# A two-layer trunk with routed experts: outputs of the experts added into the stream in memory, gathers issued three blocks ahead, and the pooling mixer begun behind one token tile

## The chip, the cores and the metric

One NeuronCore of a Trainium2 chip runs the whole program. The metric is the device time of one execution in microseconds (us), the median over several runs; the profile comes from one more execution.

## What is computed

The stream is 1024 tokens of 1024 channels in float32. Cut to what matters:

```python
for layer in range(2):
    if layer == 1:
        k, v, F = shared_kv(h, kv_norm, w_k, w_v, w_f, b_f)
    hn = rmsnorm(h, mix_norm[layer])
    h = h + (pool_mixer(hn, ...) if layer == 0 else forgetting_attention(hn, w_q, w_o, k, v, F))
    hn = rmsnorm(h, ffn_norm[layer])
    h = h + hierarchical_moe(hn, ...)
return rmsnorm(h, final_norm)
```

`pool_mixer` takes, for each of four groups of 256 channels, the mean over a trailing window (2, 4, 8 or 16 tokens) minus the token, and multiplies it by a 256x256 matrix and a scale. `hierarchical_moe` picks one of four groups and then two of its four experts for each token; an expert is a gated MLP with 256 inner channels, and its output is weighted by the token's gate before it is added to the stream.

## The kernel before

Tokens lie in T = 8 tiles of 128 (P) rows. Every product of float32 operands is made from a high part (ScalarE rounds a copy to fp32r) and a low part (VectorE subtracts the high part), with three matmuls each (`three`, L406 to L410).

**Start (L598 and on, L770 and on, L955 to L961, L1336 to L1377, L1658 and on).** SP loads x tile by tile and, behind tile 2, the pooling weights. GpSimd builds constants, among them the `band` matrices that carry the windows, and reports once, at the end (`consts`). VectorE scales the bands, normalises tile 0, scales the pooling weights; ScalarE squares all eight tiles of x for the norm and then rounds the pooling weights into `w_hi`. For each tile TensorE makes the pooled difference (`pooled`, L1670, L1673), the product with the mixer weights, a transposition of the normalised tile before (`router_turn`) and the router's logits of the one before that. The normalised tile `xn` has two buffers, which SP writes to `xn_d` in memory (L540).

**Routing (dve_moe, L1141 and on).** VectorE ranks the chosen experts; tokens get places in blocks of 128 rows, each block with rows of one expert. Up to 31 blocks (`BLOCKS`) are possible and at least 16 (`LEAST`); the number of live ones, the expert of each and whether its weights are new are read from a small table (`tab_i`), and `blocks` (L445 and on) runs a body for live blocks and counts semaphores for the rest. `pos_i` holds each token's two rows.

**Blocks (pe_moe, act_moe, dve_moe, pool_moe, sp_moe).** For a block TensorE multiplies the gate and up weights (`gate_up`, two halves), transposes the activation of the block before (`aT`), transposes the gathered rows of the next (`xT`), and makes the down product of the block before. Order in a body: gate_up half 0, aT(b-1), xT(b+1), gate_up half 1, down(b-1). Weights have three raw buffers, loaded three blocks ahead by SP; rows have two (`xg`), gathered by GpSimd with an indirect DMA (L733, L743) once the buffer's last turn is done. ScalarE copies a block's output from PSUM to `y` (L876), two buffers; SP stores it to `y_d` (L554), which is first filled with ones where it may stay unwritten (L628).

**After the blocks.** GpSimd gathers each token's two rows from `y_d` (`gather_y`, L762 and on, four buffers), VectorE adds them with their weights `wt` to the stream in SBUF (L1323) and reports `y_added`. After layer 0 SP then saves the stream to `h_d` (L637), ScalarE squares it and makes `xhat` (L984, L990), TensorE transposes it and begins the value products (`v_tile`). After layer 1 the same sums are followed by square, inverse root and the final product, and SP writes `out` (L704).

## Time and profile before

| what | us |
|---|---|
| median of three runs (1419.99 to 1429.77) | 1420.62 |
| profiled execution, its own time | 1419.38 |
| its span | 1417.5 |
| TensorE busy with matmuls | 1212.5 (86%) |
| VectorE busy | 786.0 (55%) |
| ScalarE busy | 679.5 (48%) |
| GpSimd busy | 206.9 (15%) |
| DMA: 281.88 MB moved | 199 GB/s over the span |

All durations below are from the profiled execution, with 0 at the start of its span. PE is TensorE's matmuls, DVE VectorE, ACT ScalarE, POOL GpSimd; SPq is the queue of SyncE, on which most DMAs are issued. The stages lie about as follows: mixer and router to 107, routing to 136, blocks of layer 0 from 136 to 372, sums 372 to 411, projections to 730, attention to 968, its output and the router to 1106, routing to 1130, blocks of layer 1 to 1364, sums and output to 1417.

### The profile page before, as it was taken

The page shows a single profiled execution, that of the slowest core. Times are in us where ns is not written, and L with a number is a line of the kernel's source. Part 1 is how long each engine was busy: PE and PEld are TensorE (multiplying, and loading weights), DVE is VectorE, ACT ScalarE, POOL GpSimd, SP SyncE. Part 2 cuts the span into 40 slices and gives each one's busy share as a digit, 9 for nine tenths or more (in the row PEclk, how much of TensorE's full clock was granted, in tenths as well). Part 3 has the DMA queues.
Part 4 walks back from the last instruction along what each step waited for, and adds up shares of the span by engine and source line. Part 5 has one row for each costly group of instructions (what it writes and reads, how often), then busy time and mean ns, then how long its engine had stood idle before and what let it go on. Part 6 is the DMA issues. An engine that isn't in the chain of part 4 may idle for free.

```text
span 1417.5 us, 24484 instructions
## 1 busy us (share of the span) xinstructions
PE 1212.5 (86%) x7434; PEld 1053.9 (74%) x7434; DVE 786.0 (55%) x1096; ACT 679.5 (48%) x1078; POOL 206.9 (15%) x362
## 2 busy tenths in 40 slices
PE   3894999999468999999989999998999599999930
PEld 3894787878356998787878888888999488787720
DVE  4447765776274323222168888885313767665827
ACT  3231766766364322212167777774104267666712
POOL 4001211111261130000000010100001111111026
PEclk9897999999769999999999999999999799999975
DMA  8812987986492264454675444432402199798837
GB/s 285 273 56 97 384 292 282 392 332 231 166 363 90 64 197 119 131 151 148 153 207 142 135 137 129 132 109 75 152 1 105 63 361 349 255 339 309 331 148 270
DMA packets 114951, 281.88 MB, mean 199 GB/s; under 512 B 15216, under 2 KB 48624, under 8 KB 114800
## 3 DMA queue, kind: packets, MB, share of 16 engines
q1 hardware_dynamic: 100576, 229.41, 47.6%
q0 software_dynamic: 14080, 50.34, 10.3%
q8 instruction: 46, 0.75, 0.2%
q14 instruction: 105, 0.86, 0.2%
q10 hardware_dynamic: 144, 0.52, 0.1%
HBM read 268.69 MB, written 74.45 MB: 242 GB/s over the span
## 4 chain that ended last, share of the span: by engine, by line
PE 70%; issue 7%; DMA 7%; DVE 6%; ACT 4%; POOL 3%; SPq 2%; POOLq 0%; ACTq 0%; DVEq 0%
PE ps L408 17%; PE ps L410 16%; PE ps L409 16%; PE ps L1545 5%; PE ps L1787 3%; PE ps L1803 2%; PE ps L1774 2%; DMA xn_d<-xn 2%; PE ps L1804 2%; PE ps L1775 2%; POOL yg L766 2%; PE ps L1561 2%; PE ps L1812 1%; DVE w_lo L385 1%; DMA k<-k_d 1%
## 5 line engine op out<-in xcount | busy, mean ns | idle before, releaser
L385 DVE TENSOR_TENSOR w_lo<-raw,w_hi 128x2048 fp32r<-128x2048 f32 x70 | 159.6, 2288 | 50.0 <-ACT w_hi L382 47.5
L408 PE MATMUL ps<-w_hi,xT_hi 128*128 128x512 f32 x368 | 152.0, 413 | 10.0 <-DVE w_lo L385 7.8
L410 PE MATMUL ps<-w_hi,xT_lo 128*128 128x512 f32 x368 | 145.5, 395 | 0.0
L409 PE MATMUL ps<-w_lo,xT_hi 128*128 128x512 f32 x368 | 144.2, 392 | 0.0
L382 ACT ACTIVATE w_hi<-raw 128x2048 fp32r<-128x2048 f32 x66 | 125.9, 1914 | 24.5 <-PE ps L410 23.5
L1454 DVE TENSOR_REDUCE neg_max<-ps 128x1 f32<-128x1024 f32 (+7 forms) x128 | 96.5, 755 | 35.4 <-PE ps L1776 23.0
L1078 ACT ACTIVATE group_hi<-ps 128x512 fp32r<-128x512 f32 (+2 forms) x192 | 87.6, 491 | 57.1 <-PE ps L1787 53.1
L1462 DVE TENSOR_TENSOR group_lo<-ps,group_hi 128x512 fp32r<-128x512 f32 (+2 forms) x192 | 100.2, 550 | 15.3 <-ACT group_hi L1078 13.8
L408 PE MATMUL ps<-hT_hi,w_hi 128*128 128x512 f32 x256 | 100.2, 391 | 2.1 <-issue 2.1
L409 PE MATMUL ps<-hT_lo,w_hi 128*128 128x512 f32 x256 | 99.7, 389 | 0.0
L410 PE MATMUL ps<-hT_hi,w_lo 128*128 128x512 f32 x256 | 99.7, 389 | 0.0
L1066 ACT ACTIVATE probs<-ps,neg_max 128x1024 f32<-128x1024 f32 (+7 forms) x128 | 95.8, 748 | 7.4 <-DVE neg_max L1454 7.2
L408 PEld LDWEIGHTS ps<-w_hi,xT_hi 128*128 128x128 f32 x368 | 69.7, 190 | 34.0 <-issue 20.1
L1803 PE MATMUL ps<-group_hi,v_head 128*128 128x256 f32 x320 | 87.2, 302 | 2.1 <-DVE group_lo L1462 1.4
L1441 DVE SCALAR_TENSOR_TENSOR kq_stage<-ps,kq_stage 128x512 fp32r<-128x512 f32 x32 | 22.1, 689 | 115.6 <-ACT kq_stage L1050 115.6
L1787 PE MATMUL ps<-ident,probs 128*128 128x128 f32 x576 | 84.7, 274 | 0.3 <-DVE group_lo L1462 0.3
L1050 ACT ACTIVATE kq_stage<-ps 128x512 fp32r<-128x512 f32 x32 | 19.1, 598 | 136.6 <-PE ps L410 136.6
L835 POOL TENSOR_TENSOR o_tok<-o_pair 128x256 f32<-128x256 f32 x32 | 23.5, 735 | 416.6 <-DVE o_pair L1469 416.6
L385 DVE TENSOR_TENSOR w_lo<-raw_third,w_hi 128x2048 fp32r<-128x2048 f32 x30 | 68.6, 2288 | 28.3 <-ACT w_hi L382 28.3
L1264 DVE TENSOR_TENSOR xT_lo<-ps,xT_hi 128x1024 fp32r<-128x1024 f32 x48 | 58.8, 1224 | 41.1 <-ACT xT_hi L864 41.0
L410 PEld LDWEIGHTS ps<-w_hi,xT_lo 128*128 128x128 f32 x368 | 69.5, 189 | 15.8
L408 PE MATMUL ps<-w_hi,aT_hi 128*128 128x512 f32 x184 | 72.9, 396 | 9.3 <-DVEq L479 6.2
(240 smaller groups left out, 3179.5 us busy)
## 6 DMA issues: line engine op xcount, KB each, us to landing
raw<-in_w_gate SPq DMA_DIRECT2D x72, 512.0 KB
raw<-in_w_up SPq DMA_DIRECT2D x72, 512.0 KB
raw<-in_w_down SPq DMA_DIRECT2D x72, 512.0 KB
y_d<-y SPq DMA_DIRECT2D x46, 512.0 KB, 9.2
raw_third<-in_w_gate SPq DMA_DIRECT2D x32, 512.0 KB
raw_third<-in_w_up SPq DMA_DIRECT2D x32, 512.0 KB
raw_third<-in_w_down SPq DMA_DIRECT2D x32, 512.0 KB
xn_d<-xn SPq DMA_DIRECT2D x16, 512.0 KB, 2.6
```

What stands on the lines that cost most here:

```text
L382: act.activation(w_hi[:, s, :], raw_at(s, which, L), ACT.Copy).then_inc(hi_done[s], 1)
L385: dve.tensor_tensor(w_lo[:, s, :], src, w_hi[:, s, :].bitcast(F32), ALU.subtract).then_inc(lo_done[s], 1)
L408: pe.matmul(o, a_hi, b_hi, start=first, stop=False)
L409: pe.matmul(o, a_hi, b_lo, start=False, stop=False)
L410: return pe.matmul(o, a_lo, b_hi, start=False, stop=last)
L1066: act.activation(probs[:, u, 0:n], banks(2 * u, 2)[:, 0:n], ACT.Exp, bias=neg_max[:, q:q + 1], accum_out=row_sum[:, hpar, 1 - t % 4 // 2, ...
L1078: act.activation(dst, turned, ACT.Copy).then_inc(pT_hi_done, 1)
L1454: dve.tensor_reduce(neg_max[:, q:q + 1], banks(2 * u, 2)[:, 0:(ORDER[i] + 1) * P], AX.X, ALU.max, negate=True).then_inc(max_done, 1)
L1462: dve.tensor_tensor(dst, turned, high.bitcast(F32), ALU.subtract).then_inc(pT_lo_done, 1)
L1545: ins = pe.transpose(dst[:, k * P:(k + 1) * P], src[:, k:n * P:n], ident[:, :])
L1787: ins = pe.transpose(turned[:, j, :], probs[:, i % 2, k * P:(k + 1) * P], ident[:, :])
L1803: pe.matmul(o, v_head[hpar][:, j, :], group_hi[g][:, j, c:256], start=(j == 0), stop=False)
```

## The change

**Outputs of the experts.** The token weights are turned into weights by slot: VectorE splits `wt` into three bfloat16 parts and spreads them over the blocks (`slot_tables`), TensorE sums them with the one-hot `slot_of` in 16 small matmuls behind gate_up of block 0 (`weigh_slots`), VectorE adds the parts (`slot_weights`). ScalarE's copy of a block's output scales by them. GpSimd then adds the 128 rows to their tokens' rows of `h_d` with an indirect DMA that accumulates (`scatter`), each after the one before has landed; slots without a token read row S of `xn_d` and add to rows S and up of `h_d`. SP saves the stream to `h_d` tile by tile beside `xn_d`, and loads it back after all blocks (`y_all`). `y_d`, its clearing, its stores and `gather_y` are gone. `slot_of` now lies in the place of the stream's first tiles, and the first raw chunk of `w_v` in that of tiles 2 and 3, loaded during the blocks.

**Gathers.** GpSimd's body for block b issues the gather of block b+3, and gathers 0 to 2 stand ahead of the reading of the table; the buffers are still two.

**After the blocks.** After layer 0, `xhat` is made by VectorE, and the value tiles follow two tiles behind the turns instead of three. After layer 1 the eight results have a buffer each.

**Start.** The pooling weights are loaded behind tile 0 of x and are scaled, rounded and split in two halves; GpSimd builds ident and the bands first and reports each band; ScalarE squares tile 0 alone before it rounds the weights and tile 0's difference; TensorE turns ident 30 times ahead of, and 8 times behind, the first pooled difference.

The diff, cut to its core:

```diff
@@ sp_moe
             sp.dma_start(xn_d[t * P:(t + 1) * P, :], m["xn"][:, t % 2, :]).then_inc(xn_out[t % 2], 16)
+            sp.dma_start(h_d[t * P:(t + 1) * P, :], (h0, h1)[L][:, t, :]).then_inc(h_moved[t], 16)
...
-        def store_y(b, par):
-            sp.wait_ge(y_act, L * BLOCKS + b + 1)
-            sp.dma_start(y_d[bass.ds(b * P, P), :], m["y"][:, par, :]).then_inc(y_out[par], 16)
...
         for b in range(1, 3):
             load_block(b, (b, 0))
-        sp.wait_ge(y_cleared, 16)
+        if L == 0:
+            proj_load(sp, 0)
@@ sync
-            if t == 2:
+            if t == 0:
                 pw = pool_w[0].rearrange("g (c p) d -> p g c d", p=P)
...
-                sp.dma_start(y_d[LEAST * P:, :].rearrange("(p b) (c n) -> p (b c) n", p=P, n=P),
-                             bc(ones[:, :].unsqueeze(1), [P, (BLOCKS - LEAST) * D // P, P])).then_inc(y_cleared, 16)
+                sp.dma_start(xn_d[S:S + 1, :].rearrange("o (c n) -> (o c) n", n=P), ones[0:K, :])\
+                  .then_inc(spare_rows, 16)
+                sp.dma_start(h_d[S:S + P, :].rearrange("p (c n) -> p c n", n=P),
+                             bc(ones[:, :].unsqueeze(1), [P, K, P])).then_inc(spare_rows, 16)
...
-            proj_load(sp, 0)
+            sp.wait_ge(y_all, 1)
             for t in range(T):
-                sp.wait_ge(y_added, t + 1)
-                sp.dma_start(h_d[t * P:(t + 1) * P, :], h0[:, t, :]).then_inc(h_moved[t], 16)
-                if t in (3, 5, 7):
-                    proj_load(sp, (t - 1) // 2)
+                if t == 2:
+                    sp.wait_ge(lo_done[PROJ[0][0]], PROJ[0][1] + 1)
+                sp.dma_start(h0[:, t, :], h_d[t * P:(t + 1) * P, :]).then_inc(h_moved[t], 16)
+            for i in range(1, 4):
+                proj_load(sp, i)
...
+        sp.wait_ge(y_all, 2)
+        for t in range(T):
+            sp.dma_start(h1[:, t, :], h_d[t * P:(t + 1) * P, :]).then_inc(h_moved[t], 16)
@@ pool_moe
+        def scatter(b, par):
+            pool.wait_ge(y_act, L * BLOCKS + b + 1)
+            if not isinstance(b, int) or b >= 1:
+                pool.wait_ge(y_out[L][1 - par], 8 * (b + par))
+            pool.tensor_copy(idx_to[:, par:par + 1], m["to_i"][:, bass.ds(b, 1)]).then_inc(idx_to_done[L], 1)
+            pool.wait_ge(idx_to_done[L], b + 1)
+            pool.tensor_tensor(idle[:, 1:2], halfneg[:, 0:1], halfneg[:, 0:1], ALU.add)
+            pool.indirect_dma_start(
+                out=h_d[:, :], out_offset=bass.IndirectOffsetOnAxis(ap=idx_to[:, par:par + 1].bitcast(U32), axis=0),
+                in_=m["y"][:, par, :], in_offset=None, compute_op=ALU.add,
+            ).then_inc(y_out[L][par], 16)
+
         def body(b, par, place, first, last):
-            if not last:
-                gather(b + 1, 1 - par)
+            if not isinstance(b, int) or b + 3 < BLOCKS:
+                gather(b + 3, 1 - par)
+            if first:
+                pool.wait_ge(to_done, L + 1)
+                for t in range(T):
+                    pool.wait_ge(h_moved[t], 32 + 48 * L)
+            else:
+                scatter(b - 1, 1 - par)
...
-        gather(0, 0)
+        for b in range(3):
+            gather(b, b % 2)
@@ act_moe, y_copy
             if not isinstance(b, int) or b >= 2:
-                act.wait_ge(y_out[par], y_count(L, b, par))
-            act.activation(m["y"][:, par, :], banks(5, 2), ACT.Copy).then_inc(y_act, 1)
+                act.wait_ge(y_out[L][par], 8 * (b - par))
+            if isinstance(b, int) and b == 0:
+                act.wait_ge(ws_done, L + 1)
+            act.activation(m["y"][:, par, :], banks(5, 2), ACT.Copy, scale=m["ws"][:, bass.ds(b, 1)]).then_inc(y_act, 1)
@@ dve_moe
+        def slot_weights():
+            dve.wait_ge(ws_ps, L + 1)
+            parts = [ps[:, 7, z * NB:(z + 1) * NB] for z in range(3)]
+            do(dve.tensor_copy(m["ws"][:, :], parts[0]))
+            do(dve.tensor_tensor(m["ws"][:, :], m["ws"][:, :], parts[1], ALU.add))
+            dve.tensor_tensor(m["ws"][:, :], m["ws"][:, :], parts[2], ALU.add).then_inc(ws_done, 1)
...
-        for t in range(T):
-            dve.wait_ge(y_back[t % 4], 64 * L + 32 * (t // 4 + 1))
-            for j in range(2):
-                ins = dve.scalar_tensor_tensor(out=h[:, t, :], in0=yg[t % 4][:, j, :],
-                                               scalar=wt[:, j, t:t + 1], in1=h[:, t, :],
-                                               op0=ALU.mult, op1=ALU.add)
```

Three places of the order in which the engines hold their instructions. ScalarE at the start of the program, before (`pool_x` is the square of a tile of x, whose sum over a row is the norm; `dT_hi` the rounded pooled difference, `junk` the square for the router's norm, `rT` its turned tile):

```order
L955 DMA scale_bc<-in_pool_scale 128x1024
L959 ACT_TABLE_LOAD
L959 ACTIVATE pool_x,sumsq<-h_74 128x1024 x8
L961 ACTIVATE w_hi<-raw 128x2048
L966 ACTIVATE dT_hi<-ps 128x1024 x2
L945 ACTIVATE junk_96,sumsq<-h_74 128x1024
```

and now:

```order
L984 DMA scale_bc<-in_pool_scale 128x1024
L988 ACT_TABLE_LOAD
L988 ACTIVATE pool_x,sumsq<-h_75 128x1024
L993 ACTIVATE w_hi<-raw 128x1024
L998 ACTIVATE dT_hi<-ps 128x1024
L993 ACTIVATE w_hi<-raw 128x1024
L988 ACTIVATE pool_x,sumsq<-h_75 128x1024 x7
L1005 ACTIVATE dT_hi<-ps 128x1024
```

One square stands ahead of the weights instead of eight, and the other seven stand between the first tile's difference and the second's. GpSimd at the first blocks of a layer, before (`xg` are the gathered rows):

```order
L733 DMA xg_100<-xn_d,tok_i_117 128x1024
L445 TENSOR_LOAD tab_i_118
L445 ISA x2
L739 COPY idx_now<-tok_i_117 128x1
L742 TENSOR_TENSOR idle<-halfneg 128x1
L743 DMA xg_100<-xn_d,idx_now 128x1024
L739 COPY idx_now<-tok_i_117 128x1
```

and now, from the reading of the table (`TENSOR_LOAD`) on; two more gathers stand ahead of it:

```order
L457 TENSOR_LOAD tab_i_122
L457 ISA x2
L745 COPY idx_now<-tok_i_121 128x1
L748 TENSOR_TENSOR idle<-halfneg 128x1
L749 DMA xg_97<-xn_d,idx_now 128x1024
L745 COPY idx_now<-tok_i_121 128x1
L748 TENSOR_TENSOR idle<-halfneg 128x1
L749 DMA xg_97<-xn_d,idx_now 128x1024
L758 COPY idx_to<-to_i_120 128x1
L760 TENSOR_TENSOR idle<-halfneg 128x1
L761 DMA h_d<-y_103,idx_to 1152x1024
L745 COPY idx_now<-tok_i_121 128x1
```

GpSimd's queue now holds a scatter between two gathers. SP behind the blocks of layer 0, before:

```order
L554 DMA y_d<-y_104 128x1024
L453 UNCONDITIONAL_BRANCH
L455 UNCONDITIONAL_BRANCH
L350 DMA raw<-in_w_v 128x4x256 x2
L637 DMA h_d<-h_74 128x1024 x4
L350 DMA raw<-in_w_v 128x4x256 x2
L637 DMA h_d<-h_74 128x1024 x2
L350 DMA raw<-in_w_v 128x4x256 x2
L637 DMA h_d<-h_74 128x1024 x2
L350 DMA raw<-in_w_v 128x4x256 x2
```

and now:

```order
L465 COMPARE_AND_BRANCH
L465 UNCONDITIONAL_BRANCH
L641 DMA h_75<-h_d 128x1024 x8
L361 DMA raw<-in_w_v 128x4x256 x6
L646 DMA q_d<-ones 16x8x128 x2
```

The eight tiles of the stream come in from memory ahead of the value weights, where they went out between them.

## Rows read from the trace of the kernel before

**Rows 1.** Timeline of the start: start us, us, engine, line, what.

```profile
6.07 1.06 ACT L959 ACTIVATE pool_x<-h 128x1024 f32<-128x1024 f32 x1 [3.56 <-DMA h<-in_x]
...
8.95 0.23 DVE L1337 CAST ident_bf<-ident 128x128 bf16<-128x128 f32 x1 [8.95 <-POOL band L817]
...
14.42 1.28 DVE L1353 SCALAR_TENSOR_TENSOR pool_x<-h,inv,gain_bc 128x1024 f32<-128x1024 f32 x1
...
21.01 1.89 ACT L961 ACTIVATE w_hi<-raw 128x2048 fp32r<-128x2048 f32 x1
...
26.41 0.58 PE L408 MATMUL ps<-w_hi,dT_hi 128*128 128x256 f32 x1 [6.82 <-DVE dT_lo L1369]
```

**Rows 2.** Chain of waits in order of time: start us, us, what.

```profile
39.26 24.40 DMA xn_d<-xn
...
78.83 0.97 PE ps L1545 x8
...
87.93 0.97 PE ps L1545 x8
...
183.32 1.12 PE ps L1545 x10
192.66 1.12 PE ps L1545 x10
```

**Rows 3.** Busy us by stretch: PE, PEld, DVE, ACT, POOL; TensorE clock, DMA share, GB/s.

```profile
26.00:32.00 6.00, 5.58 (x32) 5.59 (x33) 0.95 (x2) 0.00 (x0) 0.00 (x0) 0.62 0.94 312
...
64.00:68.00 4.00, 2.91 (x14) 2.91 (x15) 4.00 (x4) 1.64 (x3) 0.48 (x2) 0.59 0.33 134
...
136.00:234.00 98.00, 92.16 (x434) 75.80 (x434) 60.31 (x46) 59.29 (x55) 16.80 (x32) 0.97 0.90 329
...
272.00:372.00 100.00, 94.87 (x458) 77.91 (x456) 57.19 (x48) 58.24 (x59) 11.07 (x24) 1.00 0.69 254
1130.00:1268.00 138.00, 136.62 (x663) 112.40 (x662) 89.12 (x70) 88.48 (x84) 21.22 (x46) 1.00 0.89 327
```

**Rows 4.** DMA issues: KB each, median us from issue to landing.

```profile
y_d<-y SPq DMA_DIRECT2D x46, 512.0 KB, 9.2
...
xn_d<-xn SPq DMA_DIRECT2D x16, 512.0 KB, 2.6
...
y_d<-ones SPq DMA_DIRECT2D x1, 7680.0 KB, 34.2
...
h<-h_d SPq DMA_DIRECT2D x8, 512.0 KB, 3.2
...
xg<-xn_d,idx_now POOLq DMA_INDIRECT x46, 8.0
...
xg<-xn_d,tok_i POOLq DMA_INDIRECT x2, 4.7
```

**Rows 5.** TensorE's timeline at the blocks' start and the first value tile.

```profile
124.95 0.61 PE L1579 MATMUL ps<-tok_of,slot_of 128*128 128x64 bf16 x8 [6.60 <-DVE slot_of L1222]
...
136.76 0.47 PE L408 MATMUL ps<-w_hi,xT_hi 128*128 128x512 f32 x1 [0.92 <-DVE xT_lo L1264]
...
144.11 1.97 PE L1545 MATMUL ps<-ident,xg 128*128 128x128 f32 x8 [4.36 <-DMA xg<-xn_d,idx_now]
...
151.32 0.50 PE L408 MATMUL ps<-w_hi,xT_hi 128*128 128x512 f32 x1 [0.59 <-DVE w_lo L385]
...
411.24 0.56 PE L408 MATMUL ps<-w_hi,hT_hi 128*128 128x256 f32 x1
```

**Rows 6.** Timeline and chain at the last y copies, and the first final sum.

```profile
370.48 1.02 ACT L876 ACTIVATE y<-ps 128x1024 f32<-128x1024 f32 x1 [3.68 <-PE ps L410]
...
1362.49 1.03 ACT y L876
...
1378.32 5.12 DVE L1323 SCALAR_TENSOR_TENSOR h<-yg,wt,h 128x1024 f32<-128x1024 f32 x4 [20.63 <-DMA yg<-y_d,pos_i]
```

**Rows 7.** GB/s in 40 slices of the stretch 136 to 234.

```profile
GB/s 246 380 365 420 423 411 406 406 410 400 405 410 415 406 410 299 171 251 219 257 393 284 298 283 222 237 266 221 400 396 393 35 244 234 252 334 354 356 416 418
```

More of the change, by code:

```diff
@@ L113, in trunk @@
     idx_now = small("idx_now", [P, 2], I32)
-    idle = small("idle", [P, 1])
+    idx_to = small("idx_to", [P, 2], I32)
+    idle = small("idle", [P, 3])
     limit = nc.sbuf_usable_end
@@ L315, in trunk @@
     fin_done = sem("fin_done")
-    out_done = [sem(f"out_done{q}") for q in range(4)]
+    out_done = sem("out_done")
     M_MOE0 = (1, 0, 0)
@@ L558, in body @@
                 load_block(b + 3, later(place, 3))
-            if not first:
-                store_y(b - 1, 1 - par)
         def no_load(b, par, place, last):
@@ L594, in proj_load @@
         src = w.rearrange("(p k) n -> p k n", k=K)[:, :, c * 256:(c + 1) * 256]
+        if i == 0:
+            for t in range(2, 4):
+                sp.wait_ge(h_moved[t], 32)
+            return load(sp, wv_raw[:, :], loaded[s][m % 2], [src[:, 0:4, :], src[:, 4:8, :]])
         sp.wait_ge(lo_done[s], m if i < 3 else m - 1)
@@ L746, in gather @@
             ).then_inc(gathered[L][par], 16)
-        def body(b, par, place, first, last):
-            if not last:
-                gather(b + 1, 1 - par)
-        def skip(b, par, place, last):
-            if not last:
-                count(pool, ((idx_done, idle_done), 1))
-        gather(0, 0)
-        blocks(pool, L, body, skip, skip, lambda b, place: count(pool, ((idx_done, idle_done), 2)), lambda: None)
-        pool.wait_ge(y_out[0], 16 * 16 * (L + 1))
-        pool.wait_ge(y_out[1], 16 * 15 * (L + 1))
@@ new lines, in no_gather, with flush @@
+        def no_gather(b):
+            if not isinstance(b, int) or b + 3 < BLOCKS:
+                count(pool, ((idx_done, idle_done), 1))
+        def flush(b, par, place, last):
+            scatter(b - 1, 1 - par)
+            if not isinstance(b, int) or b + 1 < BLOCKS:
+                pool.wait_ge(gathered[L][1 - par], 8 * (b + par) + 16)
+            if not isinstance(b, int) or b + 2 < BLOCKS:
+                pool.wait_ge(gathered[L][par], 8 * (b + 2 - par) + 16)
+            all_out(b - 1, 1 - par)
+            no_gather(b)
@@ L773, in pool_moe, with finish, skip_two @@
+        def finish():
+            scatter(BLOCKS - 1, 0)
+            all_out(BLOCKS - 1, 0)
+        def skip_two(b, place):
+            for q in range(2):
+                no_gather(b + q)
+        for b in range(3):
+            gather(b, b % 2)
+        blocks(pool, L, body, flush, lambda b, par, place, last: no_gather(b), skip_two, finish)
         for t in range(T):
-            if t + 4 < T:
-                gather_y(t + 4)
             rsqrt_tile(pool, t)
@@ L1045, in _ @@
             elif n == 0:
-                for t in range(4, T):
-                    act.wait_ge(h_moved[t], 32)
                 act.wait_ge(xhat_done, T)
@@ L1315, in dve_moe @@
         xT_lo_(0, 0)
+        slot_tables()
         blocks(dve, L, body, flush, skip,
@@ L1371, in _, with pool_w_lo_ @@
                .then_inc(dT_lo_done, 1)
+        def pool_w_lo_(half):
+            c = slice(half * CH // 2, (half + 1) * CH // 2)
+            return dve.tensor_tensor(w_lo[:, 0, c], raw[:, 0, c], w_hi[:, 0, c].bitcast(F32), ALU.subtract)
+        dve.wait_ge(pool_w_hi, 1)
+        pool_w_lo_(0).then_inc(pool_w_lo, 1)
+        dT_lo_(0)
+        dve.wait_ge(hi_done[0], 1)
+        pool_w_lo_(1).then_inc(lo_done[0], 1)
+        normed(1)
+        for t in range(T):
+            if t >= 1:
+                dT_lo_(t)
             if t >= 1:
@@ L1619, in down, with weigh_slots @@
             ins.then_inc(used[2], 1)
+        def weigh_slots():
+            pe.wait_ge(wt_done, L + 1)
+            for j in range(2 * T):
+                ins = pe.matmul(ps[:, 7, 0:3 * NB], m["slot_of"][:, j, :],
+                                m["wt_of"][:, j, :, :].rearrange("p z n -> p (z n)"),
+                                start=(j == 0), stop=(j == 2 * T - 1))
+            ins.then_inc(ws_ps, 1)
         def body(b, par, place, first, last):
@@ L1659, in _ @@
     def _(pe):
-        pe.wait_ge(consts, 2)
+        pe.wait_ge(bands, 1)
+        for _ in range(30):
+            pe.transpose(ps[:, 6, 0:P], ident[:, :], ident[:, :])
+        pe.wait_ge(band_done, 1)
         def pooled(t):
@@ L1712, in v_tile @@
             ins.then_inc(v_ps, 1)
-        for t in range(T + 3):
+        for t in range(T + 2):
             if t < T:
```

301 lines of the change are left out of this document (155 added, 146 removed).

## The prediction

> **What bounds the kernel now.** I read the busy times by stage first, then the chain of waits, then the timeline around the places that the change touches, and last the DMA issues with their times to landing. In the stages by expert blocks [rows 3] the reader is to see TensorE busy for nearly the whole stretch (92.16 of 98 us, 94.87 of 100, 136.62 of 138) at a granted clock of 0.97 to 1.00: one block costs what lies between two turns of gathered rows, 192.66 - 183.32 = 9.34 us [rows 2], and there are 23 blocks a layer (46 stores of y over two layers [rows 4]). The same rows show the 16 DMA engines 0.89 to 0.90 busy in two of these stretches, at 327 to 329 GB/s, and 0.69 in the third; the GB/s row [rows 7] shows slices at 400 to 423, which I take as the ceiling. So blocks are bound by TensorE with the DMA engines close behind. Outside the blocks TensorE waits: its first product with the mixer weights comes at 26.41 [rows 1], at 144.11 it has waited 4.36 us for a gather, and between the last y copy of the first layer (370.48) and the first value tile (411.24) lie 41 us, with turns of tiles in them and no product; after the last y copy of the second layer (1362.49) the span still runs to 1417.5 [rows 5, 6].
>
> **The sum** is made against the profiled execution, 1419.38 us (span 1417.5 and 1.9 around it), 1.2 us under the median of the three runs.
>
> **Part A, the mixer's start: -19 us.** Before, ScalarE squares all eight tiles (the last ends as w_hi begins, 21.01) before it splits the pooling weights, and VectorE cannot normalise tile 0 until 14.42, behind the bands [rows 1]. After, the bands need neither the other constants nor each other. Tile 0 has landed at 6.07; the pooling weights now stand right behind it in SP's queue. I put VectorE's band work (four windows between 8.95 and 14.42 before, 1.3 us each and more; now each starts as GpSimd delivers it) at 3.7 to 8.9, normalising to 10.2 (1.28 by the row), the pooled matmuls to 12.2 (30 added transposes stand ahead of them and 8 behind), dT_hi at 13.5, dT_lo at 15.1. The first mixer matmul moves from 26.41 to about 15.2: -11. Of the following squares seven now stand ahead of dT_hi of tile 1 (7 x 1.3 us from 14.6, to 23.7); this costs about 1.5 us, which the first mixer product gives back: it ran at granted clock 0.62 in 26 to 32 [rows 3]. Tile 2 then stands 13 us earlier. The rest comes from memory traffic. The chain of waits has one transfer of 24.40 us from 39.26, a store of xn [rows 2], where such a store takes 2.6; beside it runs the clearing of y_d, 7,680 KB that land after 34.2 us [rows 4]. That stalls normalising and TensorE, and 64 to 68 shows 2.91 busy of 4 at clock 0.59 [rows 3]. Against an even 9.1 us a tile (87.93 - 78.83 [rows 2]) I count 6 us lost there. y_d is gone; 512 KB of spare rows are written in its place, and 8 stores of h are added to a stretch that is otherwise idle for DMA. -13 - 6 = -19. Bounds: -12 (clock stays low, the loads of x behind the pooling weights come late) and -22.
>
> **Part B, the first layer's blocks: -0.5 us.** Three terms. (1) Gather 1 is issued behind gather 0 instead of behind the reading of the tables and the weight loads. TensorE's 4.36 us of waiting at 144.11, and the low clock after it, go: from 136.76 the second block starts at 151.32 [rows 5] where two halves of 2.8 us, one turn and its splitting would let it start near 143.2. -8; 0 if the weights of block 1 are late in its place. (2) TensorE gets 16 small matmuls a layer for the weights by slot; eight like them took 0.61 us [rows 5], so 1.5. VectorE's seven added small operations and the 1536-wide product ahead of the blocks (some 3.5 us by their sizes) lie in its wait for turn 1, three more behind the splitting of block 0. (3) Every block's store of y becomes a read, an add and a write of 512 KB, and this is the unknown. Unloaded, a gather of that size takes 4.7 us to land and a store 2.6; among the weight loads they take 8.0 and 9.2 [rows 4]. The new operation is a gather's descriptor work with two reads: from below it costs what the loaded gather costs, 8.0 us; from above, two such in a row, 16. I take the gather plus one more 512 KB at the rate that the loading added (8.0 - 4.7 = 3.3), so 11. Each waits for the last to land and needs some 0.7 us of index copy and issue ahead, so the row of them runs at 11.7 us while the weights are loading and at about 6.7 otherwise, against 9.4 for a block. The two y buffers hold some 6 us of lag, and 7 of 23 blocks load no weights and give 2.7 us back each: 15 x 2.3 - 7 x 2.7 - 6 = 10 at this price, 0 at 9.5 us; I take +6. The DMA engines themselves: 0.90 x 98 + 0.89 x 38 + 0.69 x 100 = 191 us busy [rows 3] (0.89 for 234 to 272 as in its neighbours), plus 23 x 0.52 MB / 0.41 = 29: 220 of 236, still inside. B = -8 + 1.5 + 6 = -0.5; from -8 to +45.
>
> The gather queue is held by the new wait: in GpSimd's order a scatter of block b-1 stands between the gathers for b+3 and b+4, so whatever holds the scatter holds the gather. A gather now has two blocks (19 us) and takes 8; it is hidden until a scatter is late by more than 9.
>
> The row shows that a gather takes 4.7 us unloaded and 8.0 under load [rows 4]. The Trainium skill ("DMA: Bandwidth & Descriptors", section Anatomy of one DMA) has about 2.0 us plus the bytes over 436 GB/s for such a DMA, an estimate of 3.2 us for 512 KB and 4.4 us for 1 MB; by it no scatter would ever be late and 6 us a layer would leave the sum. The trace has 1.5 us more than this even unloaded and does not agree. The same page (section Rules for kernel authors) says that an accumulating DMA reads its destination and writes it later; by that the two reads would be there, as the 11 us have them; no row here shows one.
>
> **Part C, between the layers: -15 us.** Today y copies end at 371.5, the store and SP's counting through the skipped blocks release the gathers of y, and tile 0's value product starts at 411.24 [rows 5, 6]. After: the scatter of the last block waits for the one before it (copied 5 us earlier; to about 374), lands near 380, then SP loads h back (3.2 us [rows 4] for the first, then one each 1.3 us by 512 KB / 410 GB/s). Square, inverse root, VectorE's x-hat, transposes and the split of tile 0 take some 7 us, and the value product waits for the turn of tile 2, whose place in memory holds raw w_v until VectorE has split it (near 384): it starts at about 396. 411 - 396 = 15. Bounds -10 and -22. The remaining loads of w_v come behind the eight tiles; their cover is the first value pass (some 30 us).
>
> **Part D, the second layer's blocks: +7.5 us.** No gather was waited for there (136.62 of 138 busy [rows 3]), so only 1.5 + 6. From +1.5 to +40.
>
> **Part E, the tail: -20 us.** From the last y copy (done 1363.5) the first sum starts at 1378.32 and eight rounds of gather, two sums, square, root and product run one behind the other in the 39 us that are left [rows 6]. After: scatter landed about 1370.5, eight loads (2.6 + 4.19 MB / 410 GB/s = 12.8) to 1383.7, with the products of VectorE (1.3 each) inside; the eight stores queue behind the loads and take another 10.2 and 2.6: 1396.5 instead of 1417. -20; bounds -12 and -24.
>
> Sum: -19 - 0.5 - 15 + 7.5 - 20 = -47. 1419.4 - 47 = 1372, and 1 more for the median: **1373 us**.
>
> **Rivals.**
> *Scatters wholly hidden.* For it: the DMA engines are at 0.69 for 100 us, and 8.0 us under load is below 9.4. Against: two reads. Both terms of 6 go: 1361.
> *DMA engines saturate.* If the add costs them three passes (2 x 29 = 58 us more a layer), 191 + 58 = 249 against 236: +13 a layer on top of mine, and the late weights cost about as much again at bursts: 1373 + 2 x 18 = 1409.
> *The row of scatters becomes the bound, and the kernel gets slower.* Place: GpSimd's wait for the scatter before, then ScalarE's y copy waiting two blocks back. If one takes 13 us to land even when weights have slowed with it, a block costs 13.7 instead of 9.4: 23 x 4.3 = 99 us a layer, 198 in all, less the 60 of A, C, E and the gather: about 1555. It decides from the point at which 46 blocks lose 60 us, 1.3 each: a landing of 10.0 us on average over loaded and unloaded blocks. For it: a y store takes 9.2 under load. Against: unloaded operations take 2.6 and 4.7, and slower blocks unload the queues.
> *The change doesn't do what it says* (mixer still behind all squares): A shrinks to -6, 1386. The listing of ScalarE speaks against it.
>
> **How the numbers follow.** Forecast as summed 0.52; scatters hidden 0.24; saturation 0.10; only A or C failing 0.05; scatter chain as bound 0.09. A measurement of this kernel tells apart about 1%, 14 us. Faster by over 1% (under 1406): 0.52 + 0.24 + 0.05 + a third of 0.10, less some for the forecast's own spread: 0.83. Within 1%: 0.08. Slower: 0.09. The range leaves out half of the scatter chain's and saturation's upper parts and little below: 1343 (hidden scatters with the better bounds of C, A, E) to 1412.
>
> **What would show it.** Mixer: first product near 15 and no xn store over 4 us. Blocks: median landing of the scatter-add between 8 and 13 us, turns still 9.3 to 9.6 us apart where no weights load, TensorE's idle time ahead of down products ended by y copies. Between layers: value product near 25 us after the last y copy instead of 40. Tail: 33 us from the last y copy to the end instead of 54. I am wrong if ScalarE's y copy waits for the scatter in most blocks, or if the turn of x waits for gathers.

## The result, and the profile after

| | before | after |
|---|---|---|
| device time, median | 1421.26 us (1419.99 to 1429.77, 4 runs) | 1400.93 us (1396.68 to 1413.45, 4 runs) |
| profiled execution; its span | 1419.38; 1417.5 | 1400.16; 1398.3 |
| ratio, 95% interval | | 0.9855 [0.9821, 0.9889] |

The kernel became faster by 20 us, 1.4%. The forecast was 1373, with a gain of 47 us: 1400.9 lies inside its range, and the gain is less than half of the forecast's. Here and below, ratios, their intervals and the median in run 6 leave out executions more than 1.5% above the fastest of the same kernel. The page after, its busy row of TensorE and the chain that ended last by engine and by line:

```profile
PE 1225.6 (88%) x7504; PEld 1064.1 (76%) x7504; DVE 760.2 (54%) x1095; ACT 675.0 (48%) x1071; POOL 336.0 (24%) x482
...
PE 55%; DMA 22%; issue 8%; DVE 4%; POOL 4%; ACT 4%; SPq 2%; POOLq 1%; DVEq 0%; ACTq 0%
DMA h_d<-y,idx_to 19%; PE ps L420 12%; PE ps L422 11%; PE ps L421 11%; PE ps L1860 3%; PE ps L1601 3%; PE ps L1876 2%; PE ps L1847 2%; PE ps L1877 2%; PE ps L1848 2%; PE ps L1617 2%; POOL idx_to L758 2%; DMA xg<-xn_d,idx_now 1%; PE ps L1739 1%; PE ps L1885 1%
```

The new transfer, the scatter, heads the chain by line with 19% of the span. The DMA issues, beside [rows 4]:

```profile
h<-h_d SPq DMA_DIRECT2D x24, 512.0 KB, 4.4
xn_d<-xn SPq DMA_DIRECT2D x16, 512.0 KB, 2.7
...
xg<-xn_d,idx_now POOLq DMA_INDIRECT x50, 9.3
h_d<-y,idx_to POOLq DMA_INDIRECT x46, 9.1
xg<-xn_d,tok_i POOLq DMA_INDIRECT x2, 4.6
```

Four marks cut both spans into the forecast's five parts. They are the rows of [rows 5, 6] before, and these after (timeline of TensorE and ScalarE; the row at 127.96 is no mark but the first turn of gathered rows that had to wait):

```profile
120.52 0.47 PE L420 MATMUL ps<-w_hi,xT_hi 128*128 128x512 f32 x1 [1.17 <-DVE xT_lo L1314]
...
127.96 1.97 PE L1601 MATMUL ps<-ident,xg 128*128 128x128 f32 x8 [4.47 <-DMA xg<-xn_d,idx_now]
...
368.02 1.11 ACT L910 ACTIVATE y<-ps,ws 128x1024 f32<-128x1024 f32 x1 [4.05 <-PE ps L422]
...
394.20 0.56 PE L420 MATMUL ps<-w_hi,hT_hi 128*128 128x256 f32 x1
...
1362.65 1.11 ACT L910 ACTIVATE y<-ps,ws 128x1024 f32<-128x1024 f32 x1 [7.15 <-PE ps L422]
```

| part | before | after | change | forecast |
|---|---|---|---|---|
| A, to the first gate product (136.76; 120.52) | 136.76 | 120.52 | -16.2 | -19 |
| B, from there to the last y copy of layer 0 | 233.72 | 247.50 | +13.8 | -0.5 |
| C, from there to the first value product | 40.76 | 26.18 | -14.6 | -15 |
| D, from there to the last y copy of layer 1 (attention with it) | 951.25 | 968.45 | +17.2 | +7.5 |
| E, from there to the end of the span | 55.01 | 35.65 | -19.4 | -20 |
| sum | 1417.5 | 1398.3 | -19.2 | -47 |

A, C and E came nearly as forecast: 50 of 54 us. The blocks gave 31 of them back, where 7 were forecast. The chain of waits from 150 to 366 us shows where (start us, us, what; its shares by line ahead):

```profile
by line: DMA h_d<-y,idx_to 85.6%; issue 7.3%; POOL idx_to L758 6.0%; POOL idle L760 1.9%; POOLq L460 0.6%; POOLq L758 0.3%; POOLq L472 0.2%; POOLq L737 0.1%; POOLq L481 0.1%; POOLq L368 0.1%; POOLq L745 0.1%; POOLq L746 0.1%; POOLq L757 0.0
...
213.91 11.15 DMA h_d<-y,idx_to
...
225.21 1.54 POOL idx_to L758
...
227.18 9.48 DMA h_d<-y,idx_to
...
237.89 1.72 issue
239.61 8.99 DMA h_d<-y,idx_to
...
248.75 1.63 POOL idx_to L758
...
250.81 6.08 DMA h_d<-y,idx_to
```

(A "turn" is TensorE's transposition of one block's gathered rows; "landing" is the moment at which a DMA's data has arrived.) For 216 us the chain runs through one scatter after another and hardly touches TensorE. The 23 scatters of layer 0 are issued from 150.2 to 371.9, 10.08 us apart; those of layer 1 10.53 apart. A turn of TensorE before was 9.34 [rows 2]. Between a landing and the next issue lie 0.9 to 3.0 us here (1.8 in the mean of seven), not the 0.7 of the forecast.

What waits behind is seen in GpSimd's timeline, then TensorE's, at one block:

```profile
239.61 1.61 POOL L761 DMA_INDIRECT h_d<-y,idx_to  x1 [0.15 <-issue]
...
241.85 1.01 POOL L749 DMA_INDIRECT xg<-xn_d,idx_now  x1
248.75 1.63 POOL L758 COPY idx_to<-to_i 128x1 int32 x1 [5.89 <-DMA h_d<-y,idx_to]
```

```profile
239.25 0.94 PE L1601 MATMUL ps<-ident,xg 128*128 128x128 f32 x6 [1.10 <-DMA xg<-xn_d,idx_now]
...
251.10 1.16 PE L1601 MATMUL ps<-ident,xg 128*128 128x128 f32 x8 [2.02 <-DMA xg<-xn_d,idx_now]
```

The gather stands behind the scatter in GpSimd's queue. It goes out at 241.85 for a turn that could have begun at 249.1 and begins at 251.10. The forecast gave it two blocks of time; it had one, and landed in 9.3 us. By the waits over the whole program, GpSimd stood 189.1 us for the scatter before, 40 times, and TensorE 22.2 us for gathers, 14 times:

```profile
POOL idx_to L758 <- DMA h_d<-y,idx_to: 189.1, 40, 8.6
...
PE ps L1601 <- DMA xg<-xn_d,idx_now: 22.2, 14, 4.5
```

TensorE's waits for gathers in the blocks of layer 0, after and before:

```profile
PE ps L1601 <- DMA xg<-xn_d,idx_now: 13.3, 8, 4.5
```

```profile
PE ps L1545 <- DMA xg<-xn_d,idx_now: 4.4, 1, 4.4
```

These 8.9 us, and 3.8 us more of busy time (226.4 against 222.5), are most of part B's 13.8. Part D holds the projections and attention as well: up to the first gate product of layer 1 it took 719.4 us (718.5 before), from there to the last y copy 249.1 (232.8 before). Of these 16.3 us, 8.9 are waits for gathers (none but the first before), 3.5 more waits put down to issue, and 7.3 more busy time at a granted clock of 0.97 instead of 0.99; 3.5 us of waits for weights are gone.

The theory taken into the experiments (theory 1): the row of scatters binds the blocks, by landing and by what GpSimd does between two of them, and the held gathers pass it on to TensorE. Its rival: the DMA engines are saturated by the reads that the adding brings.

### The profile page after: what moved, and what is told of

Read it like the earlier page. It is cut to its first block, busy times and chain, and to the rows that moved or that the text cites. A ratio compares the mean times of both kernels' runs of the same rounds, so it can differ in the third digit from the quotient of the medians.

```text
span 1398.3 us, 24772 instructions
## 1 busy us (share of the span) xinstructions
PE 1225.6 (88%) x7504; PEld 1064.1 (76%) x7504; DVE 760.2 (54%) x1095; ACT 675.0 (48%) x1071; POOL 336.0 (24%) x482
## 4 chain that ended last, share of the span: by engine, by line
PE 55%; DMA 22%; issue 8%; DVE 4%; POOL 4%; ACT 4%; SPq 2%; POOLq 1%; DVEq 0%; ACTq 0%
DMA h_d<-y,idx_to 19%; PE ps L420 12%; PE ps L422 11%; PE ps L421 11%; PE ps L1860 3%; PE ps L1601 3%; PE ps L1876 2%; PE ps L1847 2%; PE ps L1877 2%; PE ps L1848 2%; PE ps L1617 2%; POOL idx_to L758 2%; DMA xg<-xn_d,idx_now 1%; PE ps L1739 1%; PE ps L1885 1%
## 5 line engine op out<-in xcount | busy, mean ns | idle before, releaser
L420 PE MATMUL ps<-w_hi,aT_hi 128*128 128x512 f32 x184 | 74.2, 403 | 12.8 <-issue 6.4
L761 POOL DMA_INDIRECT h_d<-y,idx_to x46 | 81.8, 1778 | 9.6 <-issue 8.8
```

The costliest lines, as they stand in the source:

```text
L420: pe.matmul(o, a_hi, b_hi, start=first, stop=False)
L761: pool.indirect_dma_start(out=h_d[:, :], out_offset=bass.IndirectOffsetOnAxis(ap=idx_to[:, par:par + 1].bitcast(U32), axis=0), in_=m["y"][ ...
```

## The experiments

Each kernel is the changed one with an edit, and "span" is that of its profiled execution (after: 1398.3). Executions of one kernel lie up to 17 us apart (1396.7 to 1413.5 for the changed one), and the stretch of projections and attention, which few of the edits touch, takes 714.3 to 722.7 in these profiles. So a difference of a few us between two profiles is not read by itself, and for layer 1 the blocks alone are given (249.1 in the changed kernel).

**1. A plain write for the add.**

```
-                in_=m["y"][:, par, :], in_offset=None, compute_op=ALU.add,
+                in_=m["y"][:, par, :], in_offset=None,
```

> The changed kernel with each scatter writing its 128 rows over the stream in memory instead of adding them: same rows, same bytes, same waits, so what is left out is the sum of the expert outputs (the sums onto the stream are wrong). The add's reading of the destination is gone. Theory 1, the row of scatters (each waits for the one before to land, and the gathers stand behind it in GpSimd's queue): the plain write lands faster than the 9.1 us median of the add by the missing read, some 2 us, the row's period falls from 10.6 us to below the turn of 9.4, the PE gaps behind DMA xg in the blocks (about 9 us in layer 0, 9 in layer 1) go, and the total falls by 12 to 20 us to 1381 to 1389. Theory 2, the DMA engines are saturated by the read of the destination: 30 MB of memory reads go away, the gathers (median 9.3 us) go back to the 8.0 us of before as well, and the total falls by the same or more, 15 to 25 us. Theory 3, the add costs no more than a write: landing stays at 9 us and the total within 4 us of 1401.

1375.77 us, ratio 0.966 [0.9617, 0.9703]. The scatter lands in 7.0 us; gathers in 8.2. With the reading of the destination gone, a scatter lands 2.1 us earlier. Part B falls from 247.5 to 236.2, the blocks of layer 1 to 245.4, in a profiled execution that was 8 us slower than the median. The total fell by 25 us, more than the 12 to 20 of theory 1, and the gathers went back to near 8.0, as theory 2 had it: this run doesn't tell the two apart.

**2. Two chains.**

```
-            if not isinstance(b, int) or b >= 1:
-                pool.wait_ge(y_out[L][1 - par], 8 * (b + par))
+            if not isinstance(b, int) or b >= 2:
+                pool.wait_ge(y_out[L][par], 8 * (b - par))
...
-                out=h_d[:, :], out_offset=bass...
+                out=(h_d, g_d)[par][:, :], out_offset=bass...
```

> The changed kernel with blocks of odd number adding into a second copy of the stream in memory, which is written beside the first (8 more stores of 512 KB per layer) and never read back: left out is half of the sum. Each scatter then waits for the one two back and no more for the one before; the adds themselves, their bytes and their reads of the destination stay. Theory 1, the row of scatters binds: the wait of GpSimd for a scatter's landing (about 5 us each, 189 us in all) nearly goes, gathers are issued in time, the gaps behind DMA xg go, and layer 0's blocks shorten by 9 to 14 us, layer 1's by 8 to 12; total 1377 to 1387 with some 1 to 3 us lost to the 8 more stores at the start. Theory 2, the DMA engines are saturated: same bytes, so landings grow from 9.1 us to 11 or more as two scatters share the engines, and the total stays within 4 us of 1401.

1389.73 us, 0.978 [0.9733, 0.9827]. With every add and its traffic still there, part B falls to 236.5, by 11.0; landings stay at 9.0 us. So in layer 0 it is the order, not the load of the engines: the rival falls there. The blocks of layer 1 did not gain (250.5), where theory 1 expected 8 to 12 us: there TensorE waits 3.7 us for gathers instead of 8.9, but 3.3 us more for issue and 2.6 for weights; see 8.

**3. Direct gathers.**

```
-            if isinstance(b, int) and b == 0:
+            if isinstance(b, int) and b < 3:
...
-                    in_offset=bass.IndirectOffsetOnAxis(ap=m["tok_i"][:, 0:1].bitcast(U32), axis=0),
+                    in_offset=bass.IndirectOffsetOnAxis(ap=m["tok_i"][:, b:b + 1].bitcast(U32), axis=0),
...
-                return count(pool, ((idx_done, idle_done), 1))
+                return count(pool, ((idx_done, idle_done), 3)) if b == 2 else None
```

> The changed kernel with gathers 0, 1 and 2 of each layer reading their row numbers straight from the table (no copy of the column, and one drain with one count behind all three instead of one behind gather 0). Theory 1, gather 1 is late (issued 118.4, landed 128 us) because GpSimd drains behind gather 0: it is then issued at about 113, lands at 121 to 122, turn 1 of layer 0 starts 5 to 7 us earlier (127.96 to about 122), and the same in layer 1 by 0 to 5; if the row of scatters behind binds anyway, part is given back. Total 4 to 10 us lower, 1391 to 1397. Rival, the landing of gather 1 is set by the load of the DMA engines with weights (queued behind them): issued earlier it lands no earlier, and the total stays within 2 us of 1401.

1396.23 us, 0.9836 [0.9785, 0.9888]. The wait of 4.47 us at turn 1 is gone (it comes at 123.52 instead of 127.96) and part B is 239.5, 8.0 less. But turn 5 comes only 1.2 us earlier (166.09 against 167.32): TensorE now waits for weights instead. Its waits for w_lo in layer 0's blocks, in this kernel and in the changed one:

```profile
PE ps L420 <- DVE w_lo L397: 8.2, 5, 1.8
```

```profile
PE ps L420 <- DVE w_lo L397: 5.0, 4, 1.7
```

The rest of the 8.0 lies in later blocks, where the row binds. Between the layers 2.3 us are given back, and the blocks of layer 1 are no shorter (250.9). The interval overlaps that of the changed kernel, so the total doesn't show a gain; the stretch does, in one profile.

**4. The index copy ahead of the waits.**

```
         def scatter(b, par):
+            pool.tensor_copy(idx_to[:, par:par + 1], m["to_i"][:, bass.ds(b, 1)]).then_inc(idx_to_done[L], 1)
+            pool.wait_ge(idx_to_done[L], b + 1)
             pool.wait_ge(y_act, L * BLOCKS + b + 1)
             if not isinstance(b, int) or b >= 1:
                 pool.wait_ge(y_out[L][1 - par], 8 * (b + par))
-            pool.tensor_copy(idx_to[:, par:par + 1], m["to_i"][:, bass.ds(b, 1)]).then_inc(idx_to_done[L], 1)
-            pool.wait_ge(idx_to_done[L], b + 1)
             pool.tensor_tensor(idle[:, 1:2], halfneg[:, 0:1], halfneg[:, 0:1], ALU.add)
```

> The changed kernel with the copy of a scatter's row numbers ahead of the waits for the block's outputs and for the scatter before; nothing is left out. Behind the landing stand then one idle operation and the issue in place of copy, handshake, idle operation and issue. Theory 1, the row of scatters binds in the loaded stretches: each of its periods (10.6 us) falls by 0.2 to 0.5 us, over some 15 to 18 bound scatters a layer; the total falls by 4 to 12 us to 1389 to 1397. Theory 2, saturated DMA engines: issued 0.4 us earlier the scatters land no earlier, total within 2 us of 1401.

1381.07 us, 0.9707 [0.9656, 0.9759]: 20 us below the changed kernel, more than the 4 to 12 expected. Two lines moved are worth as much as the whole change. The chain that ended last no longer has the scatter among its first fifteen lines:

```profile
PE ps L420 17%; PE ps L422 16%; PE ps L421 16%; PE ps L1601 5%; PE ps L1860 3%; PE ps L1847 2%; PE ps L1876 2%; PE ps L1877 2%; PE ps L1848 2%; PE ps L1617 2%; DVE w_lo L397 1%; DMA raw_third<-in_w_up 1%; PE ps L1739 1%; PE ps L1885 1%; ACT w_hi L394 1%
...
h_d<-y,idx_to POOLq DMA_INDIRECT x46, 9.2
```

The landing is the same 9.2 us. From the first scatter to the last, divided by 22, they stand 9.48 and 10.24 us apart in the two layers, 0.60 and 0.29 less; times 22 that is 13.2 and 6.4, and part B fell by 11.2, the blocks of layer 1 by 6.6 (to 242.5). The expectation took 15 to 18 periods at 0.2 to 0.5 us; what was gained in layer 0 is above it. TensorE's waits for these gathers fell from 13.3 to 4.3 us in layer 0 and from 8.9 to 0 in layer 1. The DMA engines were busier in part B (0.95 of it, against 0.91), which speaks against saturation once more.

**5. The edits of 3 and 4 together.**

> The two edits before together: gathers 0 to 2 read their row numbers straight from the table, and the copy for a scatter stands ahead of its waits; nothing is left out. Theory 1, the row of scatters and the late gather 1 are two separate losses: the turn-1 gap of 4.3 us in layer 0 (and 4 in layer 1) goes on top of the hoisted copy's gain of 20, total 1371 to 1378. Rival, the earlier start of the blocks only brings the row of scatters back to bind (as direct gathers alone gave 8 us at the end of layer 0 and 5 in the total): total 1378 to 1383, as with the hoisted copy alone.

1378.13 us (5 runs), 0.9683 [0.9652, 0.9714]. On top of the hoisted copy the direct gathers are worth 3 us by the medians, less than these runs tell apart; the total lies where the ranges of theory 1 and its rival meet. In the profile part B is 233.5, what it was before the change, with no wait for a gather but 8.4 us of waits for w_lo (4.4 before); the blocks of layer 1 are 239.4, still 6.6 above before.

**6. The copy doubled, and the idle operation replaced.**

```
+            pool.tensor_copy(idx_two[:, par:par + 1], m["to_i"][:, bass.ds(b, 1)])
             pool.tensor_copy(idx_to[:, par:par + 1], m["to_i"][:, bass.ds(b, 1)]).then_inc(idx_to_done[L], 1)
```

> The changed kernel with one more small copy (128 row numbers into a spare column) between a scatter's waits and its issue; nothing is left out. The copy that is there takes 0.18 us at the median and 0.5 to 0.6 in the mean, since some take up to 1.9. Theory 1, the row of scatters binds and the time between landing and next issue is its price: the second copy adds 0.2 to 0.6 us to each of some 20 to 36 bound periods, total 1406 to 1420. Theory 2, the hoisted copy gained 20 us for another reason (the gathers' place or a changed order of the transfers): total within 3 us of 1401.

1408.39 us (7 of 10 runs), 0.9897 [0.9865, 0.9929]: 6 us above the changed kernel by the ratios, 7 by the medians. The direction and the size fit theory 1, but the two intervals overlap.

```
-            pool.tensor_tensor(idle[:, 1:2], halfneg[:, 0:1], halfneg[:, 0:1], ALU.add)
+            pool.sem_inc(passed, 1)
```

> Direct gathers and hoisted copy, and the idle operation on the vector side of GpSimd between a scatter's waits and its issue replaced by an increment of an unused semaphore; nothing is left out. That idle operation took 0.29 us at the median and 0.65 in the mean with the copy hoisted, so 0.2 to 0.6 us of each bound period (28 waits for a landing) goes. If the row of scatters still binds at these: 3 to 10 us below the kernel with both edits alone. If it no longer binds anywhere: within 2 us of it.

1382.91 us, 0.9713 [0.9684, 0.9742]: not the 3 to 10 us below the kernel of 5 that a binding row would give, but 5 above, with intervals that overlap. So nothing shows that the row still binds once the copy is out of it.

**7. The start's two halves.** The clearing of `y_d` put back (7,680 KB; the expectation's 4 MB is wrong), with SP's wait for it, then instead the late start put back:

```
+        sp.wait_ge(y_cleared, 16)
...
+                sp.dma_start(y_d[LEAST * P:, :].rearrange("(p b) (c n) -> p (b c) n", p=P, n=P),
+                             bc(ones[:, :].unsqueeze(1), [P, (BLOCKS - LEAST) * D // P, P])).then_inc(y_cleared, 16)
```

> The changed kernel with the clearing of the old 4 MB buffer in memory put back where it stood (the buffer has no other use now), and waited for before the blocks' loads behind the second. Forecast's step A: of the 16 us by which the last store of normed tiles came earlier, 6 were put down to this clearing. Expected if that holds: an xn store of over 10 us again, and the last xn store about 6 us later than 91.0, at 96 to 98; total 5 to 8 us above 1401. Rival, the clearing was hidden beside the mixer's work: last xn store within 2 us of 91.

```
-            if t == 0:
+            if t == 2:
                 pw = pool_w[0].rearrange("g (c p) d -> p g c d", p=P)
...
-        x_square(0)
+        for t in range(T):
+            x_square(t)
         pool_w_hi_(0).then_inc(pool_w_hi, 1)
```

> The changed kernel with the mixer's start partly undone: the mixer's weights are loaded behind the third token tile again, and ScalarE squares all eight tiles before it rounds them; the clearing of the 4 MB buffer stays gone; nothing is left out. With the clearing put back in an earlier run the last store of normed tiles was issued at 106.6 us (91.1 without it, 107.4 is where the waits for the stores of before end), though the first mixer-weights product stood at 16.6. Theory 1, the two parts of the start hide each other (either alone leaves most of the 16 us): late start without clearing gives the first product at 22 to 27 and the last store at 98 to 103, so the early start is worth 7 to 12 only when the clearing is gone, and the clearing 4 to 9 at the old start. Rival, the clearing was the whole of it: last store within 3 us of 91 with the late start as well. Total 1401 plus what the last store loses.

In the kernel before, SP's eight xn stores are one row of its timeline:

```profile
39.26 68.43 SPq L540 DMA_DIRECT2D xn_d<-xn  x8
```

The last is issued at about 107.4. In the changed kernel that is at 91.05 us, with the clearing put back at 106.55 (96 to 98 was expected), with the late start at 99.24 (98 to 103). By these single profiles the early start is worth 8.2 us without the clearing and about 1 with it, the clearing 15.5 with the early start and 8 without. SP's timeline, of the kernel with the clearing and then of the changed one:

```profile
26.41 0.60 SPq L632 DMA_DIRECT2D y_d<-ones  x1
27.05 29.85 SPq L634 DMA_DIRECT2D xn_d<-ones  x1
...
58.12 0.71 SPq L554 DMA_DIRECT2D xn_d<-xn  x1
```

```profile
26.71 0.41 SPq L629 DMA_DIRECT2D xn_d<-ones  x1
...
30.28 0.75 SPq L552 DMA_DIRECT2D xn_d<-xn  x1
```

Behind the clearing SP's next issue takes 29.85 us instead of 0.41, and no tile of xn can leave until 58. Both total 1421 to 1422 in one run each, 21 above 1401, where part A accounts for 15.5 and 10.6 (136.01 and 131.11). The rest lies in parts B to D, and single runs don't settle it.

**8. What is left in layer 1.** Two chains with direct gathers first, as a floor:

> The kernel with two chains of scatters (odd blocks add into a second copy in memory that is never read back, so half of the sum is left out; 8 more stores of 512 KB per layer) with gathers 0 to 2 read straight from the table: neither the row of scatters nor the late gather 1 is left. It gives the floor of what can be had from these two: if it stands within 4 us of the complete kernel with direct gathers and hoisted copy (1378, 0.968 of before), that one has nothing more to win from the row; if it stands 5 us or more lower, the row still costs there. Expected 1381 to 1387, the 1389.7 of two chains less the 4 to 8 us of the late gather 1.

1386.6 us, 0.9762 [0.9715, 0.9809]. This is inside its range, but 8 us above the complete kernel of 5, so it is no floor for that one. Part B is 235.4; the blocks of layer 1 are 247.4, with no wait for a gather of `idx_now` at all: there TensorE waits 9.2 us for issue and 3.8 for weights. What the row still costs the kernel of 5 stays open. Layer 1 of the kernels so far has a second loss. VectorE is idle three times ahead of aT_lo, behind nothing that the profile shows (after, its waits from 1090 to 1365 us), where before it had one wait of this kind, of 0.3 us:

```profile
DVE aT_lo L1319 <- issue: 15.4, 3, 5.4
```

Two kernels move VectorE's code and nothing else, by memsets into a spare tile (32, then 80), on top of 5:

```
+        if L == 1:
+            for i in range(32):
+                dve.memset(spacer[:, i:i + 1], 0.0)
```

> The kernel with direct gathers and hoisted copy, with 32 memsets of one column into a spare tile put ahead of VectorE's part of the second layer; nothing is left out. They only move the code behind them. Open is a loss that the forecast did not have: in layer 1, at each of the three passes of the loop over blocks, VectorE stands idle 3.5 to 5.4 us ahead of aT_lo behind nothing that the profile shows (15.4 us in the changed kernel, 13.2 with both edits, 0.3 before), and TensorE's idle time put down to issue is 6 us (2.5 before). Theory 1, it hangs on where VectorE's loop lies in its program: moved by 32 instructions the three stalls change clearly in size (under 5 us or over 20 in sum). Rival, it hangs on the loaded DMA engines while the code is fetched or on the loop's own length: the sum stays between 10 and 18 us. The memsets themselves cost 2 to 4 us ahead of layer 1; total 1378 to 1384 with the stalls as they are, 1372 to 1378 without.

> The same with 80 memsets in place of 32. Theory 1: another place again, so the three stalls differ from those of the unmoved kernel (13.2 us) or of the one moved by 32. Rival: 10 to 18 us in sum here too. The memsets themselves cost 5 to 8 us; total 1381 to 1388 with the stalls as they are.

With 32: 1390.45 us, 0.9748 [0.9712, 0.9784]. With 80: 1378.07 us, 0.966 [0.9619, 0.9701]. VectorE's three stalls and TensorE's waits put down to issue in layer 1, with 32:

```profile
DVE aT_lo L1324 <- issue: 24.0, 3, 9.1
...
PE ps L421 <- issue: 15.9, 3, 6.5
```

and TensorE's with 80, where VectorE has no such wait at aT_lo:

```profile
PE ps L421 <- issue: 1.9, 2, 1.2
```

The stalls sum to 24.0, 13.2 and 0 us, at 32, 0 and 80 instructions. In the eleven kernels whose VectorE code is that of the changed one they sum to 7.4 to 17.0, so at one place they still vary. But 0 and 24.0 lie outside, the loop is as long in all, and the load nearly the same: where the loop lies in VectorE's program decides, and the rival (load, or the loop's length alone) falls. With 32 the blocks of layer 1 take 253.6, 14 more than without, and the total is 12 us more by the medians, 9 by the ratios. With 80 they take 239.1 against 239.4, so the stalls of 4 to 5 us cost nothing that shows there; TensorE waits 7.5 us for w_lo instead of 4.1. What in the place counts is open.

## Why the prediction was right and wrong

The forecast missed by 28 us: 14.3 in B, 9.7 in D, 2.8 in A. Two of its steps failed, that of gather 1 and that of the row of scatters.

- **A, -19; measured -16.2.** The sum held nearly, its split did not. The first mixer product came at 16.97 where 15.2 was said, and the stores of xn land in 2.7 us at the median. But "13 us for the earlier start and 6 for the clearing" treats as separate what hides one another (run 7): the two together are worth 16.4 us at the last xn store, but the early start alone 1, and the loss of the clearing alone 8. And what the forecast read as one store of 24.40 us was, as far as the kernel with the clearing shows, SP's issue held behind the clearing.
- **B, gather 1, -8; measured 0.** The change does issue it ahead of the weight loads in order, but GpSimd's drain and counting behind gather 0 hold it: gather 0 at 111.82, gather 1 at 118.38, landed 9.5 us later. TensorE waited 4.47 us, as before (4.36). Even on time the gather was not worth 8: in run 3 the second block begins 9.1 us after the first, where 6.4 was said, and by turn 5 only 1.2 us are left, as the weights are late in its place. That is the forecast's bound of 0, which it named and did not take.
- **B and D, the row of scatters, +6 each; measured about +11 in layer 0 and +7 in layer 1 (what run 4 takes away).** This is the other step that failed, in its waits more than in its size. The price of a landing was not too small: a landing of 11 was taken, 9.1 was measured. Three other numbers of it were: "some 0.7 us of index copy and issue ahead" is 1.8; the credits of 6 us for two y buffers and 2.7 for each light block were not seen (at a period of 10.9 they alone would leave nothing of the cost), as the held gather stops TensorE first; and "a gather has two blocks (19 us)" is wrong, since it goes out behind the scatter and has one (9.3 us in the row above). "Hidden until a scatter is late by more than 9" hence failed as well.
- **Slot weights, +1.5 a layer; measured 0 and 0.7.** In layer 0 the 16 products run from 133.01 to 133.86, inside the wait for w_lo, which holds the next half until 135.17. In layer 1 they take 0.7 us (1120.01 to 1120.69).
- **D beyond that.** Some 10 us of its 17.2 are neither of these: attention has 0.9, the added waits of TensorE for issue 3.5, and the rest is not assigned. None was in the sum. Run 8 shows that longer stalls of VectorE can cost 14 us, not that those of the changed kernel cost any; even without them (80 memsets) the blocks of layer 1 are 6.3 us longer than before.
- **C, -15; measured -14.6. E, -20; measured -19.4.** By their own steps: the last scatter lands and SP loads the stream back from 378.5 on, the value product stands at 394.2 where 396 was said, and the tail is 35.7 long where 33 was said. (A slip of 0.4 in its sum, 1370.5 + 12.8 = 1383.3, changes nothing.)
- **The rivals.** "The row of scatters becomes the bound" named the right mechanism. Its point of decision (slower from a landing of 10.0 us) was not reached, and its waiting engine was wrong: ScalarE's y copy waited for scatters 9.4 us in all, 6 times, and the turns for gathers carried the loss. The forecast had listed this as what would prove it wrong. Saturation fell by runs 2 and 4 for layer 0; for layer 1 run 4 alone speaks against it. Scatters wholly hidden, at 1361, was not reached by any run: by it B would be 227.2 and D 952.8, and run 5 has 233.5 and 956.7.
- **On the Trainium skill's rule** that an accumulating DMA reads its destination first ("DMA: Bandwidth & Descriptors", Rules for kernel authors): the trace agrees, by the 2.1 us between the add and the plain write. The prediction's estimate of 4.4 us from the section Anatomy of one DMA, with 1 MB for the add, does not hold here: the fastest scatter landed in 6.1 us.

The same runs give the better version: the change with direct gathers and the copy ahead of the waits, 0.968 of before instead of 0.986.

## What to carry to other kernels

When each DMA of a row must wait for the last to land, price the period from issue to issue: landing, plus every small operation between the wait and the next issue. Move all that doesn't need the landing (here the copy of the row numbers) ahead of the wait; 0.3 to 0.6 us a time were worth 20 us. Ask what else stands in the same queue behind the wait: that, not the row's own consumer, passed the loss to TensorE. And a transfer that comes earlier is worth only what the next late thing leaves of it: the gather of turn 1 came 4.4 us earlier, and 1.2 were left four turns on.

## What the runs showed of the hardware

**Small operations of GpSimd wait for long ones of VectorE.** The index copy takes 0.18 us at the median and up to 1.9. VectorE's and GpSimd's timelines of the changed kernel:

```profile
224.43 2.29 DVE L397 TENSOR_TENSOR w_lo<-raw,w_hi 128x2048 fp32r<-128x2048 f32 x1
```

```profile
225.21 1.54 POOL L758 COPY idx_to<-to_i 128x1 int32 x1 [6.07 <-DMA h_d<-y,idx_to]
226.84 0.19 POOL L760 TENSOR_TENSOR idle<-halfneg 128x1 f32<-128x1 f32 x1
```

The copy ends at 226.75, as w_lo does at 226.72. It does so again at 250.38 (w_lo 250.34). The copies of scatters took 0.64 us in the mean of layer 0, the idle operations 0.62: so an operation of 0.18 us, set between a landing and an issue, is worth three times its length. The Trainium skill ("SBUF — State Buffer", section Who interferes with whom) has the rule that a VectorE instruction with two inputs in SBUF contends with a GpSimd instruction that reads SBUF; w_lo has raw and w_hi as inputs, and the trace agrees.

**The issue of an accumulating scatter** holds GpSimd for 1.61 us at the median, that of the plain one for 1.01 and of a gather for 1.01.

**A large write whose source is read over and over** (7,680 KB from one tile of ones) holds SP's next issue for 29.85 us, where it takes 0.41 without that write. Whether its size or its source counts was not tried.

**The place of a loop in an engine's program** changed its longest stall from 0 to 9.1 us a pass (run 8).
